# An eleventh expert buffer, and the next group's gate and up products ahead of this group's down product

### What is the reference?

```python
# x: (1, 256, 1024) float32; 32 experts, hidden 256, each token goes to two experts of one group
grp  = argmax(xt @ wg + bg)                 # expert group of a token
w, i = top_k(softmax((xt @ we + be)[grp]), 2)
for each expert e:
    h = silu(xt @ w_gate[e]) * (xt @ w_up[e]) * combine[:, e]
    y = y + h @ w_down[e]
return x + y                                # all in float32
```

### What does the change do?

One more buffer, `odd_down`, holds the first two experts' down weights of odd groups. Its place is made by laying it over two tiles that are dead by then (`wbd` and the first part of `yT`) and by cutting the scratch for GpSimd's DMA descriptors from 8192 to 2048 bytes. Its first use, the down weights of group 1's first two experts, is loaded during the mixers. TensorE's order becomes: gate and up of group g+1, then down of group g. The down weights get a semaphore for each expert (each piece, in the last group), and the last group's down weights come as one load for two experts and three smaller loads for the other two.

```diff
-        yT = sb("yT", [P, 3, CT, S])
+        mix = sb("mix", [P, SLOT // 2 + 2 * CT * P + 3 * CT * S])
+        wbd = mix[:, SLOT // 2:SLOT // 2 + 2 * CT * P].rearrange("p (i c q) -> p i c q", i=2, c=CT)
+        yT = mix[:, SLOT // 2 + 2 * CT * P:].rearrange("p (b c s) -> p b c s", b=3, c=CT)
+        odd_down = mix[:, 0:SLOT]
...
+        gain2 = part(a_att, 2 * SLOT, (D,))
...
         def place(j, odd_group):
 
-            return (odd[j][:, :], odd_full[j]) if odd_group and j < NDOUBLE else (even[j], even_full[j])
+            if j >= NDOUBLE:
+                return odd_down if odd_group and j == NDOUBLE else even[j], None
+            return (odd[j][:, :], odd_full[j]) if odd_group else (even[j], even_full[j])
...
+            def down_sem(e, odd_group):
+
+                return (down_first_full[odd_group], down_second[odd_group], down_full[2], down_full[3])[e]
...
-            def down_by_row(g):
...
+            def down_first(g, odd_group):
+
+                dst = place(4, odd_group)[0]
+                src = wd_v[g][:, 0:E2] if isinstance(g, int) else wd_v[bass.ds(g, 1), :, 0:E2]
+                sp.dma_start(dst.rearrange("p (e n) -> p e n", e=E2),
+                             src.rearrange("p e c n -> p e (c n)" if isinstance(g, int) else "g p e c n -> p (g e) (c n)")
+                             ).then_inc(down_first_full[odd_group], 16)
+
+            def down_last(g, odd_group):
+
+                dst = even[5].rearrange("p (e c n) -> p e c n", e=E2, c=2)
+                w = wd_v[g] if isinstance(g, int) else wd_v[bass.ds(g, 1)].rearrange("g p e c n -> p (g e) c n")
+                sp.dma_start(dst[:, :, 0, :], w[:, E2:EG, 0, :]).then_inc(down_full[2], 16)
+                sp.dma_start(dst[:, :, 1, 0:CB], w[:, E2:EG, 1, 0:CB]).then_inc(down_full[3], 16)
+                sp.dma_start(dst[:, :, 1, CB:], w[:, E2:EG, 1, CB:]).then_inc(down_second[odd_group], 16)
...
                 if name == "sc":
                     odd_half(3, 0)
+                    down_half(1, 0, True)
+                if name == "w2":
+                    sp.wait_ge(yl_ready, 1)
+                    down_half(1, 1, True)
...
-            for g in range(1, NG - 2):
+            def down_next(g):
+                if g > 1:
+
+                    sp.wait_ge(down_done, (g - 1) * 2)
+                    experts(g, 4, g % 2 == 1)
+                sp.wait_ge(down_done, g * 2)
+                experts(g, 5)
+
+
+            gate_up_next(1, FIRST)
+            gate_up_next(2, FIRST[:2])
+            down_next(1)
+            gate_up_next(2, FIRST[2:])
+            down_next(2)
+            for g in range(3, NG - 1):
                 gate_up_next(g, FIRST)
-                sp.wait_ge(down_done, g * 2)
-                experts(g, 4)
-                experts(g, 5)
-
-            gate_up_next(NG - 2, FIRST[:2])
-            sp.wait_ge(down_done, (NG - 2) * 2)
-            experts(NG - 2, 4)
-            experts(NG - 2, 5)
-            gate_up_next(NG - 2, FIRST[2:])
+                down_next(g)
+            down_first(NG - 1, True)
             sp.wait_ge(down_done, (NG - 1) * 2)
-            down_by_row(NG - 1)
+            down_last(NG - 1, True)
...
-            act.wait_ge(yl_ready, 1)
-            act.dma_start(gain[:], ffn_norm[0].partition_broadcast(P)).then_inc(x_again, 16)
+            act.dma_start(gain2[:], ffn_norm[0].partition_broadcast(P)).then_inc(x_again, 16)
...
+                dve.wait_ge(silu_done, it + 1)
+                v.tensor_tensor(h[:], hs[:], h_ps[:, F:2 * F], ALU.mult).then_inc(h_ready, 1)
                 dve.wait_ge(hotT_done, it + 1)
                 v.tensor_copy(hotT[:], t_ps[:, 2 * P:4 * P].rearrange("p (t q) -> p t q", t=TT)).then_inc(hotT_copied, 1)
-                dve.wait_ge(silu_done, it + 1)
-                v.tensor_tensor(h[:], hs[:], h_ps[:, F:2 * F], ALU.mult).then_inc(h_ready, 1)
...
             def expert_group(it, odd_group, nth, first=False, final=False):
+
                 if first:
-                    gate_up_first()
 
                     pe.wait_ge(counts_read, 1)
-                    for b in range(1, 4):
-                        sums_begin(b)
-                else:
-                    pe.wait_ge(xg_act, it + 1)
-                    pe.wait_ge(xg_dve, it + 1)
-                    gate_up(it, odd_group, nth)
+                    sums_begin(1)
...
                 ins.then_inc(hT_done, 1)
+                if first:
+                    for b in range(2, 4):
+                        sums_begin(b)
+                if not final:
+                    pe.wait_ge(xg_act, it + 2)
+                    pe.wait_ge(xg_dve, it + 2)
+                    gate_up(not odd_group, nth if odd_group is False else nth + 1)
                 pe.wait_ge(hT_copied, it + 1)
...
-                pe.wait_ge(even_full[4], it * 32 + 32)
+                pe.wait_ge(down_first_full[odd_group], nth * 16 + 16)
                 if final:
 
-                    down(0, 0)
-                    down(1, 0)
-                pe.wait_ge(even_full[5], it * 32 + 32)
+                    first_two, other_two = range(E2), range(E2, EG)
+                    for hf in range(2):
+                        for c in range(2):
+                            down(hf, c, first_two)
+                    pe.wait_ge(down_full[2], it * 16 + 16)
+                    down(0, 0, other_two)
+                    down(1, 0, other_two)
+                    pe.wait_ge(down_full[3], it * 16 + 16)
+                    down(0, 1, other_two).then_inc(out_low, 1)
+                    pe.wait_ge(down_second[odd_group], nth * 16 + 16)
+                    down(1, 1, other_two).then_inc(down_done, 2)
+                    for hf in range(2):
+                        scatter(it, hf)
+                    return
+                pe.wait_ge(down_second[odd_group], nth * 16 + 16)
+                for j in (2, 3):
+                    pe.wait_ge(down_full[j], it * 16 + 16)
                 for hf in range(2):
-                    if not final:
-                        pe.wait_ge((xg_act, xg_dve)[hf], it + 2)
-                        down(hf, 0)
+                    down(hf, 0)
                     down(hf, 1).then_inc((out_low, down_done)[hf], 1 + hf)
-                pe.wait_ge(hotT_copied, it + 1)
                 for hf in range(2):
                     scatter(it, hf)
 
+            gate_up_first()
             expert_group(0, False, 0, first=True)
...
-    nc = bacc.Bacc("TRN2", target_bir_lowering=False, num_devices=1, dynamic_dma_scratch_size=8192)
+    nc = bacc.Bacc("TRN2", target_bir_lowering=False, num_devices=1, dynamic_dma_scratch_size=2048)
```

More of the change, by code:

```diff
@@ L142, in trunk @@
         thr = sb("thr", [P, MAXR])
-        wbd = sb("wbd", [P, 2, CT, P])
         w2 = sb("w2", [P, 2, HD])
@@ L249, in trunk @@
         slot_full = [sem(f"slot_full{i}") for i in range(RING)]
-        even_full = [sem(f"even_full{i}") for i in range(NLOAD)]
+        even_full = [sem(f"even_full{i}") for i in range(NDOUBLE)]
         odd_full = [sem(f"odd_full{i}") for i in range(NDOUBLE)]
+        down_first_full = [sem(f"down_first_full{i}") for i in range(2)]
+        down_second = [sem(f"down_second{i}") for i in range(2)]
+        down_full = [None, None, sem("down_full2"), sem("down_full3")]
         hi_ready, lo_ready, hi_used, lo_used, xh_ready = map(sem, (
@@ L389, in experts @@
                             wd_v[bass.ds(g, 1), :, e, :, :].rearrange("g p c n -> p (g c) n")
-                        sp.dma_start(dst[:, e2], src).then_inc(is_full, 16)
+                        sp.dma_start(dst[:, e2], src).then_inc(down_sem(e, odd_group), 16)
             def first_group(j):
@@ L396, in first_group, with down_half @@
                     sp.dma_start(dst[:, m], w[0][:, :, j * 2 * F:(j + 1) * 2 * F]).then_inc(even_full[j], 16)
-            def down_half(g, e):
-                dst, is_full = place(4 + e // E2, False)
+            def down_half(g, e, odd_group=False):
+                dst = place(4 + e // E2, odd_group)[0]
                 sp.dma_start(dst[:, (e % E2) * (SLOT // 2):][:, 0:SLOT // 2].rearrange("p (c n) -> p c n", c=2),
-                             wd_v[g][:, e, :, :]).then_inc(is_full, 16)
-            def down_by_row(g):
[L406 to L412, removed]
+                             wd_v[g][:, e, :, :]).then_inc(down_sem(e, odd_group), 16)
+            def down_first(g, odd_group):
[10 more added lines that the diff above has]
+                sp.dma_start(dst[:, :, 1, CB:], w[:, E2:EG, 1, CB:]).then_inc(down_second[odd_group], 16)
             def odd_half(j, m):
@@ L521, in _ @@
                             sp.wait_ge(down_done, it * 2 + (NG + b) * 2)
-                            down_by_row(i * 2 + b)
+                            down_first(i * 2 + b, b == 1)
+                            down_last(i * 2 + b, b == 1)
             sp.end_ifs()
@@ L631, in _ @@
                                 x1[:, t, :].rearrange("p (q k) -> p q k", k=KD)[:, q],
```

(14 more changed lines are left out.)

### What did one profiled run look like?

One profiled execution on the slowest core, in us unless ns is written; L12 is line 12 of the kernel. 1 busy time (PEld: TensorE's weight loads), 2 busy tenths in 40 slices (PEclk: granted clock), 3 DMA queues, 4 the chain that ended last, 5 costly groups with the idle time before them and its releaser, 6 DMA issues.

```text
span 480.6 us, 6686 instructions
## 1 busy us (share of the span) xinstructions
PE 418.0 (87%) x2749; PEld 296.9 (62%) x2749; DVE 218.6 (45%) x332; ACT 171.2 (36%) x264; POOL 40.2 (8%) x66
## 2 busy tenths in 40 slices
PE   2999899999999999999999999795692956929986
PEld 2889799999887887888878743433141332503522
DVE  3757986487799995464574641101000010000201
ACT  4558418963664455244355321111100111001101
POOL 8700480000000000000003100000000000000000
PEclk9999989999999999999999999989597996968999
DMA  8987880445550477697498879999999999999992
GB/s 299 314 280 255 312 301 5 172 176 176 175 176 1 177 252 273 247 410 259 175 350 354 346 308 427 421 421 419 426 425 423 422 421 426 425 422 419 423 391 103
DMA packets 38905, 146.74 MB, mean 305 GB/s; under 512 B 2556, under 2 KB 3697, under 8 KB 28129
## 3 DMA queue, kind: packets, MB, share of 16 engines
q1 hardware_dynamic: 37280, 143.24, 76.6%
q10 hardware_dynamic: 848, 2.62, 1.6%
q0 software_dynamic: 752, 0.55, 0.5%
HBM read 145.35 MB, written 1.05 MB: 305 GB/s over the span
## 4 chain that ended last, share of the span: by engine, by line
PE 58%; DMA 27%; DVE 9%; issue 2%; SPq 2%; ACT 1%; DVEq 0%
DMA ring<-in_exp_w_down 22%; PE psum L1486 16%; PE psum L1482 10%; PE psum L1882 7%; PE psum L1691 7%; DMA odd<-in_exp_w_up 4%; PE psum L1724 4%; DVE wl L959 2%; SPq L390 2%; PE psum L1841 1%; PE psum L1826 1%; PE psum L1664 1%; DMA tok<-in_x 1%; PE psum L1643 1%; PE psum L1584 1%
## 5 line engine op out<-in xcount | busy, mean ns | idle before, releaser
L959 DVE TENSOR_TENSOR wl<-ring,wh 128x2048 fp32r<-128x2048 f32 (+1 forms) x38 | 84.8, 2237 | 30.6 <-ACT wh L651 30.5
L651 ACT CAST wh<-ring 128x2048 fp32r<-128x2048 f32 (+1 forms) x38 | 71.0, 1869 | 56.9 <-PE psum L1486 18.5
L1882 PE MATMUL psum<-ring,a_moe 128*32 128x512 f32 x256 | 39.3, 769 | 41.5 <-DMA ring<-in_exp_w_down 39.8
L1486 PE MATMUL psum<-wh,x_parts 128*128 128x512 f32 (+1 forms) x288 | 66.9, 385 | 0.0
L1486 PEld LDWEIGHTS psum<-wh,x_parts 128*128 128x128 f32 x288 | 52.8, 191 | 11.0 <-issue 0.5
L1882 PEld LDWEIGHTS psum<-ring,a_moe 128*32 128x32 f32 x256 | 10.4, 136 | 64.6 <-issue 63.6
L1482 PE MATMUL psum<-x_parts,wh 128*128 128x256 f32 x320 | 40.9, 286 | 0.0
L1427 DVE COPY yT<-psum 128x512 f32<-128x512 f32 x8 | 5.5, 692 | 76.1 <-PE psum L1882 76.1
L1482 PEld LDWEIGHTS psum<-x_parts,wh 128*128 128x128 f32 x320 | 39.6, 194 | 0.1
L1419 DVE COPY a_moe<-psum 128x256 f32<-128x256 f32 x8 | 3.4, 425 | 73.7 <-PE psum L1866 73.7
L1486 PE MATMUL psum<-wl,x_parts 128*128 128x512 f32 (+1 forms) x144 | 34.0, 378 | 0.0
(11 more groups left out here) (298 smaller groups left out, 614.6 us busy)
## 6 DMA issues: line engine op xcount, KB each, us to landing
ring<-in_exp_w_down SPq DMA_DIRECT2D x32, 1024.0 KB, 15.8
ring<-in_w_in SPq DMA_DIRECT2D x12, 2048.0 KB, 7.7
odd<-in_exp_w_gate SPq DMA_DIRECT2D x16, 1024.0 KB, 15.4
odd<-in_exp_w_up SPq DMA_DIRECT2D x16, 1024.0 KB, 17.5
a_att<-in_exp_w_gate SPq DMA_DIRECT2D x8, 1024.0 KB, 13.7
a_att<-in_exp_w_up SPq DMA_DIRECT2D x8, 1024.0 KB, 15.7
a_rnn<-in_exp_w_gate SPq DMA_DIRECT2D x4, 1024.0 KB, 20.7
a_rnn<-in_exp_w_up SPq DMA_DIRECT2D x4, 1024.0 KB, 21.9
```

The lines of the kernel that those rows point to most:

```text
L651: a.copy(high, src).then_inc(hi_ready, 1)
L959: signal(v.tensor_tensor(low, src, halves(m, wh)[1].bitcast(fp32), ALU.subtract), lo_ready, m + 1)
L1486: ins = t_.matmul(bank(name)[:, 0:n], xp[hf][:, k, i * P:(i + 1) * P], wv[:, k, :], start=start, stop=stop)
L1882: ins = t_.matmul(xo[e * SLOTS:(e + 1) * SLOTS, hf, :], hT[:, c, e * SLOTS:(e + 1) * SLOTS], wd[e // E2][:, e % E2, c, hf * CB:(hf + 1) * ...
```

### How long did it take before?

| | us |
|---|---|
| median of 3 (lowest to highest) | 481.46 (480.86 to 484.3) |
| the profiled execution | 482.39 |
| its span in the trace | 480.6 |
| PE busy | 418.0 (87%) |
| DVE busy | 218.6 (45%) |
| ACT busy | 171.2 (36%) |
| mean HBM read and write rate over the span | 305 GB/s |

### What happened to the run time?

The edit saved 0.77% of the run time.

| | before | after |
|---|---|---|
| median of 13 runs, us | 482.75 | 479.18 |
| lowest to highest, us | 480.86 to 485.95 | 477.54 to 480.83 |
| the profiled execution, its span, us | 482.39, 480.6 | 478.88, 477.2 |

The ratio is 0.9923, with a 95% interval of 0.99 to 0.9946: 3.6 us faster, 0.8%, where the prediction said 474.5 us. In more runs the kernel before has a median of 482.75 us, 1.3 above the three that the prediction started from. The runs of one kernel lie in steps some 1.6 us apart (after the change at 477.5, 478.9 to 479.2 and 480.4 to 480.8 us), so a difference of half a microsecond between two medians can be the mix of steps.

A forecast was written before the change was run, and what follows sets the result against it. The prediction took the transfer of weights to bound the groups of experts. From 481.5 us it took 4.9 for bytes and 4.5 for the tail, added 2 for the pause: 474.1, stated as 474.5 us, range 470.5 to 479.5.

The forecast's parts named there:

- That transfers bind the groups of experts: In the stretch of a group: weight transfers bind, not TensorE; DMA engines full at 424 GB/s, PE waits 39.8 us.
- The bytes: Two 1 MiB loads of group 1's down weights move from the full stretch to the mixers, saving 4.9 us.
- The pause of the queue: At the end, the last 2 MiB wait for group 6's down product; queue stands still 1 to 3 us, 2 counted.
- The tail: After the last byte: about 11.5 us to the end before, about 7 us afterwards, saving about 4.5 us.
- The other side: Late weights hold up down_done; queue dry some 2 us in each of seven groups, about 488 us; unlikely, slower 0.06.

### Why the prediction had the right direction and twice the gain

**The main cause of the outcome.** The gain of 3.6 us is the 2 MiB of weights that moved into the mixers. With those loads alone put back into the full stretch, and everything else of the change kept, the kernel took 483.97 us instead of 479.18: they are worth 4.8 us. What is left of the change, the new order of the products and the cut-up last loads, then stood at 1.0015 of the kernel before, with an interval of 0.999 to 1.0041: no gain that can be told from zero. The prediction had counted on about 7 us, of which 2.5 at the end of the kernel. Of the 4.7 us between its 474.5 us and the measured 479.18, 1.3 are its starting point, the median of three runs, and the rest is the end of the kernel.

**That transfers bind the groups of experts: right.** After the change the DMA engines move 423 GB/s in the stretch of a group, as before (424), and TensorE waits for weights 37.8 us in all, now for gate and up weights (34.3 us) and hardly for down weights (3.5), where it waited 39.8 us for down weights. Doing the next group's gate and up products first only changed what the wait stands before.

**The bytes: right.** 2.1 MB at 424 GB/s was put at 4.9 us; undoing it alone cost 4.8. The mixers hid the loads: TensorE's busy time between 72 and 156 us is 83.26 us after and 83.23 before, while the DMA rate there rose from 126 to 139 GB/s, which is one of the two loads; the other ran between 40 and 72 us, where the rate rose from 296 to 327 GB/s and TensorE's busy time stayed at 29.86 us.

**The pause of the queue: right in kind, and nearly in size.** The prediction said that the last 2 MiB wait for group 6's down product with only 2 MiB queued meanwhile, and took 2 us for the pause. With those loads sent without the wait, into a buffer that was free long before, the last byte landed 9.6 us behind group 6's down weights; in the changed kernel it was 12.6. So the wait cost 3.0 us. By the prediction's count (2 MiB, the pause, 2 MiB) the last byte came about 12 us behind those weights, so little was missing here; but two things that it left out stand against each other in that figure. First, not all of the 4 MiB was still to come: after 455.15 us, when group 6's down weights had landed, 3.5 MB were moved (395 GB/s for 3.15 us until 458.3 us, 88 for the next 2.1 and 285 for the last 7.2), and not 4.2. Some 0.7 MB of the load queued behind them had gone ahead, so less was left to move, and the queue was dry sooner. The Trainium skill, DMA: Bandwidth & Descriptors, section Queues, rings and completion order, says that a later descriptor may finish its write before an earlier one. The trace fits that, with the 0.7 MB moved before the earlier loads had landed; it does not show that a whole load landed ahead of its turn. Second, loads that start on an empty queue come up slowly: the first 1 MiB took 6.5 us from its issue to its landing, and the rate was 156 to 287 GB/s from 460 to 464 us, where the same loads behind a full queue ran at 406 to 409.

**The tail: the step that failed.** The prediction had the end follow the last byte by 7 us, 4.5 us less than before: a few matmuls, a copy, half a scatter, the last copy and the store, since "gate and up of group 7 are long done". Measured, the end of the span (477.2 us) followed the last byte (467.7) by 9.5 us. In the kernel before it was 10.4 us: transfers ran there until 470.2 us, over 1 us longer than the prediction had read. So the tail gave 1.0 us and not 4.5, and this is most of what was missing from the gain. In the 9.5 us lie 2.0 us of the down product, which ended at 469.74 us; the whole scatter of 3.65 us, not half of it, as the new order puts both halves behind the last piece of down; and 3.8 us of last copy and store, as forecast.

The reason is that the prediction looked only at the transfer and took the rest of TensorE's work as done by then. Gate and up of group 7 were indeed done, at 454.63 us. But TensorE does down of group 6 (3.64 us) when its weights land, then the scatter of group 6 (3.63), then the transposes of group 7 with the copies between them (1.8), and only then down of group 7 (5.38), its scatter (3.65), the last copy and the store: 22.05 us from group 6's down weights to the end, with no transfer of weights in it. Counted the prediction's way, it was 12 us to the last byte and 7 us to the end: 19 us. The order before had the gate and up product of group 7, 7.07 us, wait for late weights, and then an end that had little else in it: 20.7 us from those weights (459.9 us) to the end of the span (480.6). One chain was exchanged for another, 1.35 us longer, which fits the 1.2 us by which the kernel without the early loads stood above the kernel before.

**A cost in the change that was not seen.** The last group's down product was split into two experts first and two after. The 32 matmuls took 5.38 us so, also when their weights came without the wait, and 3.57 us with all four experts side by side (in the kernel with both edits of the next paragraph) at the same granted clock of 1.00. The product of one expert takes 32 of TensorE's 128 columns. In the trace of the changed kernel the first ten matmuls of the product and the last ten, 2.3 us each, are of two experts alone, so that half of the columns have no work in that time. The Trainium skill, TensorE: Matmul & The Clock Gate, section Part 3: Packing small matmuls — row/col tiling, says that with few rows or columns most of the array sits idle unless several matmuls run in it at once. The two measured products agree.

**What shows that two limits stood side by side.** Sending the last loads without the wait left the time at 479.15 us: TensorE's chain took the same 22.09 us. Shortening TensorE's chain alone, with the transposes of group 7 between the halves of the scatter and the last four experts side by side, left it at 479.32, with a gain of about 0.5 us not ruled out: in the profiled execution TensorE came to down of group 7 earlier, waited 2.5 us for the late loads, and then ran the product in 5.34 us, with the granted clock at 0.54 to 0.61. Both edits together took 476.01 us, and the chain 18.86 us. So neither the pause nor TensorE's order alone is the cause of the missing gain; the end is the longer of the two, and they were nearly equal. The kernel with both edits is some 6.7 us faster than the kernel before (0.9861 of it, from four runs). That this is near the forecast 7 is no proof of the forecast, which had a pause and another order in it. Of the 3.2 us, how much comes from the transposes placed earlier and how much from the four experts side by side was not measured by separate runs; by the chain it is 1.4 us (down of group 7 began 7.86 us behind group 6's weights, not 9.21) and 1.8 us (3.57 for 5.38).

**The other side did not come.** The prediction feared that the queue might run dry in each of seven groups, which would have given 488 us. The rate stayed at 422 to 424 GB/s from 290 to 456 us.

### What carries over to other kernels?

Where a stream of weights binds, price a change by the bytes that it takes out of the full stretch; that term was put at 4.9 us here and measured at 4.8. For the end of the kernel draw two chains from the same event, one through the last transfers and one through the engine that still has the work before them in its queue, and take the longer: "how much follows the last byte" is the wrong question when the engine isn't idle at the last byte. And when an edit that takes a visible wait away gains nothing, try it together with the edit of the other chain before calling it useless: here medians that moved by 0.0 and -0.1 us apart moved by 3.2 us together.

### What did the runs show of the hardware beyond that?

A stop of 2.5 us in front of the last product cost more than itself. TensorE had been busy at a granted clock of 1.00, stood nearly idle (0.12 us of 2 us), and the matmuls behind the stop ran at 0.54 to 0.61: 5.34 us for 32 where the same 32 took 3.57 us with no stop, in the kernel whose last loads did not wait. In the changed kernel the gate and up products of group 7 show the same on a larger scale: after 8.69 us of waiting they took 9.18 us, against 7.07 us in the kernel before, where the wait was 1.12 us. The first line is of the kernel before, the second of the changed kernel, and the third shows the granted clock there, 0.51:

```profile
460.14 7.07 PE L1841 MATMUL psum<-odd,yT 128*32 128x512 f32 x64 [1.12 <-DMA odd<-in_exp_w_up]
...
445.45 9.18 PE L1873 MATMUL psum<-odd,mix 128*32 128x512 f32 x64 [8.69 <-DMA odd<-in_exp_w_up]
...
440.00:450.00 10.00, 4.55 (x24) 1.30 (x28) 0.00 (x0) 0.00 (x0) 0.00 (x0) 0.51 1.01 421
```

There it cost nothing, as the products ended at 454.63 us, before group 6's down weights landed at 455.15.
